# Plain heads of a first attention layer: probabilities divided on ScalarE, outputs feature-major without transposes

## The chip, the cores and the metric

One Trainium2 chip, one core. The metric is the device time of one execution in microseconds (us). The core's engines have queues of their own and meet at semaphores: TensorE (PE, matmuls and transposes into PSUM), VectorE (DVE), ScalarE (ACT), GpSimd (POOL) and SyncE (SP, which issues most DMAs).

## The reference, cut to what matters

Two decoder layers on 256 tokens with 2048 features, all in float32. Layer 0 projects the normalised, modulated input to queries, keys and values of two groups of heads. Eight plain heads (group A, 128 features each) attend causally; with 256 tokens there is a single key block, so the block selection falls away. Four differential heads (group B) subtract two softmax maps. The outputs of all heads go side by side through one output projection.

```python
p = jax.nn.softmax(logits, axis=-1).astype(v.dtype)        # group A: causal over 256 keys
... jnp.einsum('bhqk,bhkd->bhqd', p_own, v_own)
y = jnp.concatenate([merge_heads(ya), merge_heads(yb)], axis=-1)
return y @ w_out
```

For one plain head and one query the output is the sum over keys of exp(score - top) times the value row, divided by the sum of the exponentials. The division may be made on the exponentials or on the output.

## The kernel before

**Weights.** A projection runs in *pairs*: a pair is two blocks of 128 input features by 512 columns of weights for both token tiles (128 tokens each), 12 matmuls in `pair` (L1413). Every float32 weight is split in two parts: ScalarE copies the raw weight to `w_hi` (`hi`, L490), VectorE subtracts that from the raw weight to `w_lo` (`lo`, L837), and three products make up one. There are four buffers of each part (PAIRS), so `hi` of a pair waits until TensorE has used the pair four places back (`pair_used`), `lo` waits for `hi`, and TensorE for `lo`. SP loads raw weights (`weights`, L408) and adaLN tiles (`ada`, L398); VectorE multiplies each adaLN tile by the condition (L841, 128 x 2048), and SP issues further loads in its program's order as tiles are done (`ada_done`).

**Units.** Layer 0 is cut into four *units* u = 0 to 3 of four map rows each: 0 and 1 are the plain heads (kind "A"), 2 and 3 the differential ones ("B"). The projection of unit i takes 24 pairs (three blocks of eight: query, key, value columns), and between these pairs the attention of unit i-1 is worked off. Which step stands behind which pair is written out by hand: the tables AB_PE, AB_ACT and AB_DVE (L141 to L143) give, for each engine, a step's place counted from the pair AB_LATER[i] (L158: 5 for i = 1, 1 for i = 2). On each engine the step stands behind that pair's own work, so an engine that waits in a step also holds back the pairs behind it.

**Steps of a plain unit before.** `scores` (PE) puts scores with the causal mask into banks 4 to 6; the first token tile has 128 keys, the second 256. `tops` (VectorE, L1002 to L1010) takes the row maxima. `exps` (ScalarE, L594) writes eight pieces of exponentials to `probs` (128 and 256 columns for each of four heads) with their sums in `den`. `recip` (VectorE, L1020) inverts the sums. `pT01` and `pT23` (PE, L1411) transpose the exponentials, three blocks of 128 x 128 a head, into banks 7 and 6, and `copy0` to `copy3` bring them back to `probs`, heads 0 and 2 by ScalarE (L602), heads 1 and 3 by VectorE (L1083). The transposes of heads 2 and 3 wait for the copies of heads 0 and 1, whose banks they use (`pT_act`, `pT_dve`). `out` (PE, L1558 to L1561) multiplies with the transposed exponentials stationary and the values moving, so outputs come with tokens in rows. `y` (VectorE, L1104) divides them by the sums; `yT` (PE, 8 transposes) turns them to features in rows in banks 6 and 7, and `hi`/`lo` of the tables (L619, L1111) split that into `hT_hi` and `hT_lo` for the output projection. `q_transposes` and `k_transposes` (L1494, L1503) serve the next unit in banks 4, 5 and 6, 7; rotary work (`ab_rope`, L984) stands on VectorE behind pairs 11 and 19.

Of the kernel before, what the change touches and what calls it, by code (L numbers as in the profile page):

```python
# [34 lines left out]
P = 128  # L35
# [103 lines left out]


AB_PE = {0: "scores", 4: "pT01", 6: "pT23", 8: "out", 11: "yT"}  # L141
AB_ACT = {4: "exps", 8: "copy0", 10: "copy2", 12: "norm", 15: "hi"}
AB_DVE = {4: "tops", 5: "recip", 8: "copy1", 10: "copy3", 12: "y", 15: "lo"}  # L143

TAIL_PE = {0: "scores", 4: "pT01", 6: "out", 9: "yT"}
TAIL_ACT = {4: "exps", 8: "copy0", 10: "norm", 13: "hi"}
# [40 lines left out]
def kernel_program(nc, T):  # L187
# [31 lines left out]
    with ExitStack() as ctx:  # L219
# [143 lines left out]
        scaled_act = sem("c_probs_scaled_act")  # L363
        scaled_dve = sem("c_probs_scaled_dve")
        rden_done = sem("c_rden_done")
        w_done = sem("w_done")
        pT_done = sem("pT_done")
        pT_act = sem("pT_copied_act")
# [114 lines left out]
        def _(act):  # L483
# [101 lines left out]
            def exps(u, scale, pr, c=False):  # L585
# [10 lines left out]
                                                    accum_out=den[:, t, h:h + 1])  # L596
                last.then_inc(probs_done, 1)

            def copy_pT(dst, done, b=7):

                act.wait_ge(pT_done, done)
                nc.scalar.activation(dst, bank(b)[:, 0:384], ACT.Copy).then_inc(pT_act, 1)  # L602

            def sub_norm(u):

                act.wait_ge(o_done, u + 1)
                act.wait_ge(y_done, u)
                for t in range(TT):
                    for h in range(2):
                        last = nc.scalar.activation(y[:, t, 256 * h:256 * h + 256],  # L610
                                                    ps[:, (4 + t) * 512 + 256 * h:(4 + t) * 512 + 256 * h + 256],
                                                    ACT.Square, accum_out=ssq[:, 4 + 2 * t + h:5 + 2 * t + h])
                last.then_inc(sub_sq, 1)
                act.wait_ge(sub_ms, u - 1)
                nc.scalar.activation(rstd[:, 4:8], ssq[:, 4:8], ACT.Sqrt).then_inc(sub_root, 1)
# [50 lines left out]
            def ab_stage(stage, u, kind):  # L666

                if stage == "exps":
                    exps(u, 128 ** -0.5, probs)
                if stage == "copy0":  # L670
                    copy_pT(probs[:, 0, :], heads_before(u, kind) + 1)
                if stage == "copy2" and kind == "A":
                    copy_pT(probs[:, 2, :], heads_before(u, kind) + 3)
                if stage == "norm" and kind == "B":
                    sub_norm(u)
                if stage == "hi":
                    y_hi(u, 4 * u, 4, 6)

            def ab(i, prev):
# [150 lines left out]
        def _(dve):  # L830
# [251 lines left out]
                dve.wait_ge(pT_done, done)  # L1082
                nc.vector.tensor_copy(dst, bank(b)[:, 0:384]).then_inc(pT_dve, 1)  # L1083

            def y_out(u, kind):

                dve.wait_ge(o_done, u + 1)
                if kind == "B":
                    dve.wait_ge(sub_sq, u - 1)
                    nc.vector.tensor_scalar(ssq[:, 4:8], ssq[:, 4:8], 1.0 / 256, SUBLN_EPS, ALU.mult, ALU.add).then_inc(sub_ms, 1)  # L1090
                    dve.wait_ge(sub_root, u - 1)
                    nc.vector.reciprocal(rstd[:, 4:8], rstd[:, 4:8])
                    dve.drain()
                    nc.vector.tensor_scalar(rstd[:, 4:8], rstd[:, 4:8], 1.0 - LAMBDA_INIT, None, ALU.mult)
                    dve.drain()
                    for t in range(TT):
                        for h in range(2):
                            last = stt(out=y[:, t, 256 * h:256 * h + 256],
                                       in0=ps[:, (4 + t) * 512 + 256 * h:(4 + t) * 512 + 256 * h + 256],
                                       scalar=rstd[:, 4 + 2 * t + h:5 + 2 * t + h], in1=subln[:, :],  # L1100
                                       op0=ALU.mult, op1=ALU.mult)
                else:
                    for t in range(TT):
                        last = tt(y[:, t, :].rearrange("p (h d) -> p h d", h=4),  # L1104
                                  bank(4 + t).rearrange("p (h d) -> p h d", h=4),
                                  rden[:, 0, t, :].unsqueeze(2).broadcast_to([P, 4, 128]), ALU.mult)
                last.then_inc(y_done, 1)

            def y_lo(u, at, n, b):
# [58 lines left out]
            def ab_stage(stage, u, kind):  # L1168

                B = kind == "B"  # L1170
                if stage == "tops":
                    tops(u, 128 ** -0.5)
                if stage == "recip" and not B:
                    recip(u)
                if stage == "copy1":
                    copy_pT(probs[:, 2 if B else 1, :], heads_before(u, kind) + 2, 6)
                if stage == "copy3" and not B:
                    copy_pT(probs[:, 3, :], heads_before(u, kind) + 4, 6)
                if stage == "y" and not B:
                    y_out(u, kind)  # L1180
                if stage == "lo":
                    y_lo(u, 4 * u, 4, 6)

            def ab(i, prev):
                for n in range(24):
                    lo(*UNIT[i], n)
                    if i == 1 and n in (1, 3):
                        ab_rope(0, n // 2)
                    ab_stage(AB_DVE.get(n - AB_LATER[i]), i - 1, prev)
                    if i == 1 and n == 3:  # L1190
                        dve.wait_ge(lam_exp, 1)
# [12 lines left out]
                    if n == 4:  # L1204
                        ada_behind(*UNIT[i], 5)
                        combine(i - 1)
                    if n == 12:
                        y_out(i - 1, prev)
                    if n not in (5, 11):
                        ada_behind(*UNIT[i], n)  # L1210
                    if n == 12:
                        ada_behind(*UNIT[i], 11)
# [15 lines left out]
            for n in range(32):  # L1228
                lo(AB_OUT, 0, n)
                ab_stage(TAIL_DVE.get(n), 3, "B")  # L1230
                if n == 4:
                    ada_behind(AB_OUT, 0, 4)
                    combine(3)
                if n == 10:
                    y_out(3, "B")
                if n == 16:
                    gate_row(0)
                if n in (17, 19, 27):
                    j = (17, 19, 27).index(n)
                    dve.drain()  # L1240
                    update(j, j % 2, USED_CREDIT + AB_OUT.pair(0, AB_OUT_DONE[j]), 1)
                if n != 4:
                    ada_behind(AB_OUT, 0, n)
# [163 lines left out]
        def _(pe):  # L1407
# [147 lines left out]
            def outputs(pTs, v, o0, o1):  # L1555
# [5 lines left out]
                    last = mm(o1(h), pT[:, 2 * P:3 * P], v(h, 1), start=False, stop=True)  # L1561
                last.then_inc(o_done, 1)

            def y_transposes(u, src, n, b):
                pe.wait_ge(y_done, u + 1)
                for k in range(n):
                    for t in range(TT):
                        last = tr(ps[:, b * 512 + k * SEQ + t * P:b * 512 + k * SEQ + (t + 1) * P],
# [17 lines left out]
            def ab_stage(stage, u, kind):  # L1586
# [8 lines left out]
                if stage == "pT01":  # L1595
                    if B:
                        pe.wait_ge(w_done, u - 1)
                    else:
                        pe.wait_ge(probs_done, u + 1)
                    p_transposes(probs[:, 0, :], 7)  # L1600
                    p_transposes(probs[:, 2 if B else 1, :], 6)
                if stage == "pT23" and not B:
                    pe.wait_ge(pT_act, 2 * u + 1)
                    p_transposes(probs[:, 2, :], 7)
                    pe.wait_ge(pT_dve, 2 * u + 1)
                    p_transposes(probs[:, 3, :], 6)
                if stage == "out":
# [1 line left out]
                    pe.wait_ge(pT_act, done)  # L1609
                    pe.wait_ge(pT_dve, done)  # L1610
                    pe.wait_ge(v_copied, u + 1)
                    d = 256 if B else 128
                    outputs([probs[:, h, :] for h in range(0, 4, 2 if B else 1)],
                            lambda h, t: v_ab[:, t, d * h:d * h + d],
                            lambda h: bank(4)[:, d * h:d * h + d], lambda h: bank(5)[:, d * h:d * h + d])
                if stage == "yT":
                    y_transposes(u, y, 4, 6)

            def ab(i, prev):
                for b in range(3):  # L1620
# [4 lines left out]
                    for p in range(8):  # L1625
# [5 lines left out]
                        if i == 1 and n == AB_K_AT[0]:  # L1631
                            k_transposes(0)
                        if n == AB_Q_AT[i]:
                            q_transposes(i)
                        if n == AB_K_AT[i]:
                            pe.wait_ge(yTl_done, i)
# [252 lines left out]
```

## Time and profile before

| | |
|---|---|
| median of 3 runs | 2211.43 us (2211.43 to 2211.9) |
| profiled execution | 2210.82 us, of which the span from first to last instruction 2209.0 us |
| TensorE busy | 2136.7 us, 97% of the span |
| VectorE busy | 1620.0 us, 73% |
| ScalarE busy | 986.1 us, 45% |
| chain that ended last | PE 83%, VectorE 10%, DMA 3%, ScalarE 3% |
| granted TensorE clock, mean | 0.987 |

Busy shares are means over the whole run; the two plain units take only the stretch from about 150 to 260 us. The timeline gives, for each row, start, duration, engine, line, operation, output and inputs with sizes, and, in brackets, the idle time of that engine just before with what ended it. Matmuls overlap: the cost of one in a stream is the distance from start to start, not its duration. A float32 matmul with two recorded passes counts twice in a row's "x".

### The profile page before, as it was taken

To read this page: it belongs to the slowest core of one execution; us is meant where nothing else is said; L and a number is where in the kernel's file an instruction comes from. 1 tells how busy PE (TensorE), PEld (TensorE's weight loads), DVE (VectorE), ACT (ScalarE), POOL (GpSimd) and SP (SyncE) were. 2 spreads that over 40 slices of the span, in tenths; PEclk is the share of its full clock that TensorE was granted. 3 is DMA by queue.
4 is the path that set the end of the run, shared out by engine and by line. 5 is a ranking of instruction groups with operands and counts; after the bars stand their busy time and mean duration, and the time that the engine had idled before them with its cause. 6 is when DMAs were issued, how large, how long until landed. Compare 5 with 4: busy or idle time off the path is not lost.

```text
span 2209.0 us, 25961 instructions
## 1 busy us (share of the span) xinstructions
PE 2136.7 (97%) x9844; PEld 1755.8 (79%) x9844; DVE 1620.0 (73%) x1681; ACT 986.1 (45%) x1312; POOL 9.4 (0%) x21
## 2 busy tenths in 40 slices
PE   4799999999999999999999999999999999999998
PEld 3578888878888888888887877778888888888886
DVE  6999898988789988777667676686665555455546
ACT  4354444454443344434445456554444344434444
POOL 0000000000000000000000000000000000000000
PEclk7899999999999999999999999999999999999999
DMA  9978879859889999977755533458765555555543
GB/s 395 420 315 313 308 308 375 345 233 363 336 325 369 383 381 379 382 285 289 285 209 233 204 139 125 146 210 323 283 246 191 191 191 190 190 190 190 191 152 152
DMA packets 82557, 593.02 MB, mean 268 GB/s; under 512 B 9424, under 2 KB 9584, under 8 KB 10912
## 3 DMA queue, kind: packets, MB, share of 16 engines
q1 hardware_dynamic: 81216, 587.31, 69.4%
q0 software_dynamic: 1248, 4.44, 0.6%
q8 instruction: 62, 1.02, 0.2%
q14 instruction: 31, 0.25, 0.0%
HBM read 589.62 MB, written 2.10 MB: 268 GB/s over the span
## 4 chain that ended last, share of the span: by engine, by line
PE 83%; DVE 10%; DMA 3%; ACT 3%; DVEq 1%; issue 1%; SPq 0%; ACTq 0%
PE ps L1423 26%; PE ps L1425 26%; PE ps L1424 26%; DVE w_lo L837 3%; DMA ada_raw<-in_ada 2%; PE ps L1411 2%; DVE ada_raw L841 2%; DMA raw<-in_ab_in 1%; PE ps L1451 1%; PE ps L1453 1%; PE ps L1452 1%; ACT w_hi L490 1%; DVE work L981 1%; DVEq L980 0%; ACT ada_raw L594 0%
## 5 line engine op out<-in xcount | busy, mean ns | idle before, releaser
L837 DVE TENSOR_TENSOR w_lo<-raw,w_hi 128x1024 fp32r<-128x1024 f32 x728 | 878.9, 1223 | 409.5 <-ACT w_hi L490 405.2
L490 ACT ACTIVATE w_hi<-raw 128x1024 fp32r<-128x1024 f32 x728 | 762.3, 1059 | 933.8 <-PE ps L1425 753.7
L1423 PE MATMUL ps<-w_hi,xT_hi 128*128 128x512 f32 x1940 | 768.7, 396 | 27.6 <-DVE xT_lo L1141 25.8
L1425 PE MATMUL ps<-w_hi,xT_lo 128*128 128x512 f32 x1940 | 760.0, 392 | 0.0
L1424 PE MATMUL ps<-w_lo,xT_hi 128*128 128x512 f32 x1940 | 759.3, 391 | 0.0
L1423 PEld LDWEIGHTS ps<-w_hi,xT_hi 128*128 128x128 f32 x1940 | 366.7, 189 | 108.3 <-DVE xT_lo L1141 28.0
L1425 PEld LDWEIGHTS ps<-w_hi,xT_lo 128*128 128x128 f32 x1940 | 366.8, 189 | 78.0
L1424 PEld LDWEIGHTS ps<-w_lo,xT_hi 128*128 128x128 f32 x1940 | 367.4, 189 | 74.1
L841 DVE SCALAR_TENSOR_TENSOR ada_raw<-ada_raw,cond 128x2048 f32<-128x2048 f32 x176 | 402.0, 2285 | 8.9 <-DMA ada_raw<-in_ada 7.2
L1423 PE MATMUL ps<-w_hi,hT_hi 128*128 128x512 f32 x896 | 351.5, 392 | 0.1
L1425 PE MATMUL ps<-w_hi,hT_lo 128*128 128x512 f32 x896 | 348.8, 389 | 0.0
L1424 PE MATMUL ps<-w_lo,hT_hi 128*128 128x512 f32 x896 | 348.7, 389 | 0.0
L1423 PEld LDWEIGHTS ps<-w_hi,hT_hi 128*128 128x128 f32 x896 | 168.2, 188 | 36.8 <-issue 1.3
L1425 PEld LDWEIGHTS ps<-w_hi,hT_lo 128*128 128x128 f32 x896 | 168.2, 188 | 35.2
L1424 PEld LDWEIGHTS ps<-w_lo,hT_hi 128*128 128x128 f32 x896 | 168.3, 188 | 34.1
L1411 PE MATMUL ps<-ident,work 128*128 128x128 f32 x440 | 64.1, 281 | 24.3 <-ACT work L637 18.1
L1411 PEld LDWEIGHTS ps<-ident,work 128*128 128x128 f32 x440 | 53.6, 144 | 36.1 <-ACT work L637 18.3
L1262 DVE TENSOR_TENSOR hT_lo<-ps,hT_hi 128x512 f32 (+1 forms) x44 | 30.4, 692 | 66.3 <-ACT hT_hi L734 66.1
L734 ACT ACTIVATE hT_hi<-ps 128x512 f32 (+1 forms) x44 | 26.4, 599 | 91.8 <-PE ps L1411 91.8
L494 ACT ACTIVATE xT_lo<-x 128x512 fp32r<-128x512 f32 x40 | 24.8, 621 | 30.1 <-DVE x L909 22.8
L650 ACT ACTIVATE ps<-ps,mod 128x256 f32<-128x256 f32 x16 | 8.0, 534 | 63.5 <-DVE mod L1161 62.2
L1223 DVE TENSOR_TENSOR x<-x,work 128x1024 f32<-128x1024 f32 x26 | 31.9, 1226 | 1.9
(185 smaller groups left out, 878.2 us busy)
## 6 DMA issues: line engine op xcount, KB each, us to landing
ada_raw<-in_ada SPq DMA_DIRECT2D x176, 1024.0 KB, 6.8
raw<-in_ffn_in SPq DMA_DIRECT2D x176, 1024.0 KB, 5.0
raw<-in_ffn_out SPq DMA_DIRECT2D x88, 1024.0 KB, 5.2
raw<-in_ab_in SPq DMA_DIRECT2D x48, 1024.0 KB, 8.9
raw<-in_swa_in SPq DMA_DIRECT2D x20, 1024.0 KB, 5.1
raw<-in_ab_out SPq DMA_DIRECT2D x16, 1024.0 KB, 7.4
raw<-in_swa_out SPq DMA_DIRECT2D x16, 1024.0 KB, 5.4
spare<-in_ada SPq DMA_DIRECT2D x8, 1024.0 KB, 9.0
```

The costliest lines, as they stand in the source:

```text
L490: nc.scalar.activation(w_hi[:, p % PAIRS, :, :], raw[:, t % RAW, 2 * (p % 2):2 * (p % 2) + 2, :], ACT.Copy).then_inc(hi_ready, 1)
L494: return nc.scalar.activation(squared[:, t, ds(j * NT, NT)], x[:, t, ds(j * NT, NT)], ACT.Square, accum_out=squares[:, t, ds(j, 1)])
L734: nc.scalar.activation(hT_hi[:, ds(2 * j, 2), :], bank(4 + b).rearrange("p (k s) -> p k s", k=2), ACT.Copy).then_inc(hTh_done, 1)
L837: tt(w_lo[:, p % PAIRS, :, :], raw[:, (p // 2) % RAW, 2 * (p % 2):2 * (p % 2) + 2, :], w_hi[:, p % PAIRS, :, :].bitcast(F32), ALU.subtract ...
L841: nc.vector.scalar_tensor_tensor(out=ada_slot[slot], in0=ada_slot[slot], scalar=1.0, in1=cond[:, :], op0=ALU.mult, op1=ALU.mult, accum_out ...
L981: last = tt(dst, dst, tmp, ALU.add)
L1223: tt(xs, xs, upd, ALU.add).then_inc(evacuated, 1)
L1262: tt(hT_lo[:, ds(2 * j, 2), :], bank(4 + b).rearrange("p (k s) -> p k s", k=2), hT_hi[:, ds(2 * j, 2), :].bitcast(F32), ALU.subtract).then ...
L1411: return nc.tensor.transpose(out, in_, ident[:, :])
L1423: mm(out, hi[:, kt, tok], w_hi[:, q % PAIRS, k, :], start=(kt == 2 * ps0), stop=False)
L1424: mm(out, hi[:, kt, tok], w_lo[:, q % PAIRS, k, :], start=False, stop=False)
L1425: last = mm(out, lo[:, kt, tok], w_hi[:, q % PAIRS, k, :], start=False, stop=(kt == 2 * ps1 - 1))
```

## The change

For units 0 and 1, ScalarE divides the exponentials in place right after the sums are inverted (`scale_probs`, eight activations with a scale per row, in place "scale" of AB_ACT: behind `hi` of the pair with number 5 + AB_LATER[i], that is pair 10 in unit 0 and pair 6 in unit 1). The transposes wait for it half by half (`ab_scaled`). The outputs are then computed with the values stationary and the transposed probabilities moving (`outputs_T`), which gives features in rows at once, in banks 4 and 5. The step y on VectorE and the 8 transposes yT go away for these units. The split into hT_hi and hT_lo reads banks 4 and 5 two pairs earlier in ScalarE's and VectorE's order ("hiA", "loA"), and the query transposes into the same banks wait for it.

The core of the diff:

```diff
-AB_ACT = {4: "exps", 8: "copy0", 10: "copy2", 12: "norm", 15: "hi"}
-AB_DVE = {4: "tops", 5: "recip", 8: "copy1", 10: "copy3", 12: "y", 15: "lo"}
+AB_ACT = {4: "exps", 5: "scale", 8: "copy0", 10: "copy2", 12: "norm", 13: "hiA", 15: "hi"}
+AB_DVE = {4: "tops", 5: "recip", 8: "copy1", 10: "copy3", 13: "loA", 15: "lo"}
...
+            def scale_probs(u):
+
+                act.wait_ge(ab_rden, u + 1)
+                for h in range(4):
+                    for t in range(TT):
+                        part = probs[:, h, 128 * t:128 + 256 * t]
+                        last = nc.scalar.activation(part, part, ACT.Copy, scale=rden[:, 0, t, h:h + 1])
+                    if h % 2:
+                        last.then_inc(ab_scaled, 1)
...
+                if stage == "scale" and kind == "A":
+                    scale_probs(u)
...
-                if stage == "hi":
+                if stage == "hiA" and kind == "A":
+                    y_hi(u, 4 * u, 4, 4)
+                if stage == "hi" and kind == "B":
                     y_hi(u, 4 * u, 4, 6)
...
-                else:
-                    for t in range(TT):
-                        last = tt(y[:, t, :].rearrange("p (h d) -> p h d", h=4),
-                                  bank(4 + t).rearrange("p (h d) -> p h d", h=4),
-                                  rden[:, 0, t, :].unsqueeze(2).broadcast_to([P, 4, 128]), ALU.mult)
...
                 if stage == "recip" and not B:
-                    recip(u)
+                    dve.wait_ge(probs_done, u + 1)
+                    nc.vector.reciprocal(rden[:, 0, :, :], den[:, :, :]).then_inc(ab_rden, 1)
...
-                if stage == "y" and not B:
-                    y_out(u, kind)
-                if stage == "lo":
+                if stage == "loA" and not B:
+                    y_lo(u, 4 * u, 4, 4)
+                if stage == "lo" and B:
                     y_lo(u, 4 * u, 4, 6)
...
+            def outputs_T(u):
+
+                for h in range(4):
+                    yT = ps[:, 4 * 512 + h * SEQ:4 * 512 + (h + 1) * SEQ]
+                    mm(yT, v_ab[:, 0, h * P:(h + 1) * P], probs[:, h, 0:SEQ], start=True, stop=False)
+                    last = mm(yT[:, P:SEQ], v_ab[:, 1, h * P:(h + 1) * P], probs[:, h, SEQ:3 * P], start=False, stop=True)
+                last.then_inc(yT_done, 1)
...
-                        pe.wait_ge(probs_done, u + 1)
+                        pe.wait_ge(ab_scaled, 2 * u + 1)
...
                 if stage == "pT23" and not B:
+                    pe.wait_ge(ab_scaled, 2 * u + 2)
                     pe.wait_ge(pT_act, 2 * u + 1)
...
-                if stage == "yT":
+                if stage == "yT" and B:
                     y_transposes(u, y, 4, 6)
...
                         if n == AB_Q_AT[i]:
+                            if prev == "A":
+                                pe.wait_ge(yTl_done, i)
                             q_transposes(i)
```

ScalarE in unit 0: `L490` (`L492` after) is the weight copy `hi` of pairs 10, 11, 12 and so on, L594 (L596) the exponentials, L602 (L614) the copy of a head's transposes, L607 the new divisions. Before:

```order
L594 ACTIVATE gate,den<-ps,negtop 128x256 x4
L490 ACTIVATE w_hi<-raw 128x1024 [waits pair_used,raw_landed1]
L490 ACTIVATE w_hi<-raw 128x1024 [waits pair_used]
L490 ACTIVATE w_hi<-raw 128x1024 [waits pair_used,raw_landed2]
L490 ACTIVATE w_hi<-raw 128x1024 [waits pair_used]
L602 ACTIVATE gate<-ps 128x384 [waits pT_done]
```

After:

```order
L596 ACTIVATE gate,den<-ps,negtop 128x256 x4
L492 ACTIVATE w_hi<-raw 128x1024 [waits pair_used,raw_landed1]
L607 ACTIVATE gate<-gate,rden 128x128 [waits ab_rden_done]
L607 ACTIVATE gate<-gate,rden 128x256
...
L492 ACTIVATE w_hi<-raw 128x1024 [waits pair_used]
L492 ACTIVATE w_hi<-raw 128x1024 [waits pair_used,raw_landed2]
L492 ACTIVATE w_hi<-raw 128x1024 [waits pair_used]
L614 ACTIVATE gate<-ps 128x384 [waits pT_done]
```

The eight divisions (six of them where the dots are) stand between the weight copies of pairs 10 and 11, behind a wait for VectorE's reciprocal.

TensorE in unit 0, without the rows of the weight pairs between (each "..." is one or more pairs): L1411 (L1423 after) are transposes, of probabilities in `gate` and of y or queries in `work`; L1558 to L1561 the outputs before, L1580 and L1581 after. Before:

```order
L1411 MATMUL ps<-ident,gate 128x128 [waits probs_done]
...
L1411 MATMUL ps<-ident,gate 128x128 [waits pT_copied_act]
...
L1411 MATMUL ps<-ident,gate 128x128 [waits pT_copied_dve]
...
L1558 MATMUL ps<-work,gate 128x128 [waits v_copied,pT_copied_dve,pT_copied_act]
...
L1411 MATMUL ps<-ident,work 128x128 [waits y_done]
...
L1411 MATMUL ps<-ident,work 128x128 [waits roped]
```

After:

```order
L1423 MATMUL ps<-ident,gate 128x128 [waits ab_probs_scaled]
...
L1423 MATMUL ps<-ident,gate 128x128 [waits pT_copied_act,ab_probs_scaled]
...
L1423 MATMUL ps<-ident,gate 128x128 [waits pT_copied_dve]
...
L1580 MATMUL ps<-gate,work 128x256 [waits v_copied,pT_copied_dve,pT_copied_act]
L1581 MATMUL ps<-gate,work 128x128
...
L1423 MATMUL ps<-ident,work 128x128 [waits roped,yT_lo_done]
```

The transposes behind `y_done` are gone, the probabilities' transposes wait for the divisions, and the query transposes wait for the residue of the transposed outputs as well.

## Rows read from the trace of the kernel before

**Rows 1.** By stretch: us; busy PE, PEld, DVE, ACT, POOL; clock, DMA, GB/s.

```profile
170.00:180.00 10.00, 8.83 (x43) 7.17 (x42) 10.00 (x11) 3.12 (x4) 0.00 (x0) 1.00 0.68 259
```

**Rows 2.** Waits of TensorE, 100 to 330 us: total, times, longest.

```profile
PE ps L1411 <- DVE gate L1083: 1.2, 1, 1.2
```

**Rows 3.** Timeline of VectorE in unit 0: start, duration, engine, line, operation.

```profile
163.90 0.20 DVE L1020 RECIPROCAL rden<-den 128x8 f32<-128x8 f32 x1
164.16 1.22 DVE L837 TENSOR_TENSOR w_lo<-raw,w_hi 128x1024 fp32r<-128x1024 f32 x1
...
172.03 2.36 DVE L837 TENSOR_TENSOR w_lo<-raw,w_hi 128x1024 fp32r<-128x1024 f32 x2
174.31 0.55 DVE L1083 COPY gate<-ps 128x384 f32<-128x384 f32 x1
...
179.25 0.55 DVE L1083 COPY gate<-ps 128x384 f32<-128x384 f32 x1
...
199.11 1.22 DVE L1111 TENSOR_TENSOR hT_lo<-ps,hT_hi 128x1024 fp32r<-128x1024 f32 x1
```

**Rows 4.** Timeline of ScalarE in unit 0: weight copies of pairs 10 and 11.

```profile
161.63 2.04 ACT L490 ACTIVATE w_hi<-raw 128x1024 fp32r<-128x1024 f32 x2
```

**Rows 5.** Timeline of TensorE in unit 0, pT01 to the query transposes.

```profile
167.11 0.82 PE L1411 MATMUL ps<-ident,gate 128*128 128x128 f32 x6
...
173.25 0.49 PE L1411 MATMUL ps<-ident,gate 128*128 128x128 f32 x3
174.91 0.55 PE L1411 MATMUL ps<-ident,gate 128*128 128x128 f32 x3 [1.17 <-DVE gate L1083]
...
180.75 1.05 PE L1558 MATMUL ps<-work,gate 128*128 128x128 f32 x8
...
183.34 0.48 PE L1423 MATMUL ps<-w_hi,xT_hi 128*128 128x512 f32 x1
...
191.61 1.03 PE L1411 MATMUL ps<-ident,work 128*128 128x128 f32 x8
192.40 0.48 PE L1423 MATMUL ps<-w_hi,xT_hi 128*128 128x512 f32 x1
...
195.22 1.04 PE L1411 MATMUL ps<-ident,work 128*128 128x128 f32 x8
```

**Rows 6.** Timeline in the sliding-window attention: reciprocal, four divisions, next weight copy.

```profile
1276.75 0.20 DVE L1041 RECIPROCAL rden<-den 128x8 f32<-128x8 f32 x1
...
1276.99 1.50 ACT L786 ACTIVATE gate<-gate,rden 128x128 f32<-128x128 f32 x4 [0.51 <-DVE rden L1041]
...
1278.39 1.04 ACT L490 ACTIVATE w_hi<-raw 128x1024 fp32r<-128x1024 f32 x1
```

**Rows 7.** Timeline of VectorE and TensorE in unit 1.

```profile
229.86 0.20 DVE L1020 RECIPROCAL rden<-den 128x8 f32<-128x8 f32 x1
230.13 1.23 DVE L837 TENSOR_TENSOR w_lo<-raw,w_hi 128x1024 fp32r<-128x1024 f32 x1
...
235.76 0.55 DVE L1083 COPY gate<-ps 128x384 f32<-128x384 f32 x1
...
239.21 0.82 PE L1411 MATMUL ps<-ident,gate 128*128 128x128 f32 x6
```

**Rows 8.** Two early TensorE gaps (timeline); the stretches behind them (as rows 1).

```profile
60.26 0.79 PE L1423 MATMUL ps<-w_hi,xT_hi 128*128 128x512 f32 x1 [4.80 <-DVE xT_lo L1141]
...
73.88 0.50 PE L1423 MATMUL ps<-w_hi,xT_hi 128*128 128x512 f32 x1 [2.81 <-DVE xT_lo L1141]
...
60.00:62.00 2.00, 1.75 (x4) 1.46 (x5) 2.00 (x2) 0.00 (x0) 0.00 (x0) 0.50 0.99 414
62.00:64.00 2.00, 2.00 (x6) 1.51 (x6) 2.00 (x4) 0.00 (x0) 0.00 (x0) 0.50 1.01 422
...
74.00:76.00 2.00, 2.00 (x6) 1.54 (x7) 2.00 (x3) 0.00 (x0) 0.00 (x0) 0.65 0.99 414
76.00:78.00 2.00, 2.00 (x6) 1.58 (x5) 2.00 (x4) 0.00 (x0) 0.00 (x0) 0.50 1.02 426
```

More of the change, by code:

```diff
@@ L365, in kernel_program @@
         rden_done = sem("c_rden_done")
+        ab_rden = sem("ab_rden_done")
+        ab_scaled = sem("ab_probs_scaled")
         w_done = sem("w_done")
@@ L604, in sub_norm @@
             def sub_norm(u):
-                act.wait_ge(o_done, u + 1)
-                act.wait_ge(y_done, u)
+                act.wait_ge(o_done, u - 1)
+                if u > 2:
+                    act.wait_ge(y_done, u - 2)
                 for t in range(TT):
@@ L1083, in copy_pT @@
                 nc.vector.tensor_copy(dst, bank(b)[:, 0:384]).then_inc(pT_dve, 1)
[L1085 to L1095, printed above, removed]
-                    for t in range(TT):
[L1097 to L1101, printed above, removed]
-                else:
-                    for t in range(TT):
-                        last = tt(y[:, t, :].rearrange("p (h d) -> p h d", h=4),
-                                  bank(4 + t).rearrange("p (h d) -> p h d", h=4),
-                                  rden[:, 0, t, :].unsqueeze(2).broadcast_to([P, 4, 128]), ALU.mult)
@@ new lines, in y_out @@
+            def y_out(u):
+                dve.wait_ge(o_done, u - 1)
+                dve.wait_ge(sub_sq, u - 1)
+                nc.vector.tensor_scalar(ssq[:, 4:8], ssq[:, 4:8], 1.0 / 256, SUBLN_EPS, ALU.mult, ALU.add).then_inc(sub_ms, 1)
+                dve.wait_ge(sub_root, u - 1)
+                nc.vector.reciprocal(rstd[:, 4:8], rstd[:, 4:8])
+                dve.drain()
+                nc.vector.tensor_scalar(rstd[:, 4:8], rstd[:, 4:8], 1.0 - LAMBDA_INIT, None, ALU.mult)
+                dve.drain()
+                for t in range(TT):
+                    for h in range(2):
+                        last = stt(out=y[:, t, 256 * h:256 * h + 256],
+                                   in0=ps[:, (4 + t) * 512 + 256 * h:(4 + t) * 512 + 256 * h + 256],
+                                   scalar=rstd[:, 4 + 2 * t + h:5 + 2 * t + h], in1=subln[:, :],
+                                   op0=ALU.mult, op1=ALU.mult)
@@ L1207, in ab @@
                     if n == 12:
-                        y_out(i - 1, prev)
+                        y_out(i - 1)
                     if n not in (5, 11):
@@ L1234, in _ @@
                 if n == 10:
-                    y_out(3, "B")
+                    y_out(3)
                 if n == 16:
@@ L1562, in outputs @@
                 last.then_inc(o_done, 1)
+            def outputs_T(u):
[4 more added lines that the diff above has]
+                last.then_inc(yT_done, 1)
             def y_transposes(u, src, n, b):
-                pe.wait_ge(y_done, u + 1)
+                pe.wait_ge(y_done, u - 1)
                 for k in range(n):
@@ L1611, in ab_stage @@
                     pe.wait_ge(v_copied, u + 1)
[L1612 to L1615, printed above, removed]
-                if stage == "yT":
+                    if B:
+                        outputs([probs[:, h, :] for h in (0, 2)], lambda h, t: v_ab[:, t, 256 * h:256 * h + 256],
+                                lambda h: bank(4)[:, 256 * h:256 * h + 256], lambda h: bank(5)[:, 256 * h:256 * h + 256])
+                    else:
+                        outputs_T(u)
+                if stage == "yT" and B:
                     y_transposes(u, y, 4, 6)
```

## The prediction

> **What bounds the kernel now.** I read the table of busy time by stretch first: from about 130 us on TensorE is busy almost without a gap, so a microsecond that it loses is a microsecond of the end, unless TensorE later waits for something that doesn't move with it. In the stretch of the first plain unit, VectorE is full as well (10.00 of 10 us) while TensorE is busy 8.83 and ScalarE 3.12 [rows 1]. The list of waits then says what the missing time was: of the waits of TensorE between 100 and 330 us, the one inside the two changed units is 1.2 us for a copy of transposed probabilities on VectorE, L1083 [rows 2]. The timeline shows the chain behind it. After the reciprocal of the first unit (163.90) VectorE works without idle time: the residue of pair 11 (164.16), the rotary work of the next query block, an adaLN tile, the residues of pairs 12 and 13 (172.03), then the copy (174.31) [rows 3]. The second half of the pT23 transposes starts at 174.91, 0.05 us after that copy ends, with 1.17 us of waiting before it [rows 5]. So in this one place VectorE's queue is the bound and TensorE follows it; everywhere else around the units TensorE leads. That makes the order of work on ScalarE and VectorE matter more here than the work that TensorE is spared.
>
> **What TensorE is spared.** The eight transposes of y of unit 0 hold it from 191.61 to 192.40, 0.79 us; start to start is the cost here, since single matmul records overlap [rows 5]. Unit 1 has the same group, so 2 x 0.79 = 1.58 us go, all of it on the path. The outputs cost nothing either way: before, 12 float32 matmuls of 128 columns, 2.59 us from 180.75 to 183.34 [rows 5]; after, 4 of 256 and 4 of 128, the same 1,536 columns. A matmul's cost here need not be proportional to its columns, so I keep 0.2 us per unit in both directions.
>
> **What VectorE is spared.** Its two divisions of the outputs go, and the reciprocal's drain. Both stood in places where TensorE wasn't waiting, behind the copy of 174.31, so I give them nothing.
>
> **The division on ScalarE.** It stands behind the weight copy of pair 10 (hi, L490) and ahead of that of pair 11, in ScalarE's own order. It waits for the reciprocal, and the reciprocal stands on VectorE behind the residue of pair 10, which needs that same weight copy. So ScalarE sits from the end of hi 10, about 162.7 [rows 4], until the reciprocal at 163.90. What follows is read from the layer's sliding-window attention, which has this form already: reciprocal at 1276.75, first division at 1276.99, four divisions (two of 128 and two of 256 columns) later the next weight copy at 1278.39, so 0.24 us and then 1.40 us for four [rows 6]. Eight are 2.80 us. In unit 0: 163.90 + 0.24 + 2.80 = 166.94 for hi 11, which started at about 162.6 before (two such copies in 2.04 us) [rows 4]. One copy and its handover take some 1.1 us, so residue 11 starts at about 168.04 instead of 164.16 [rows 3]: **3.88 us** of VectorE idle, in the middle of the chain that already bounded TensorE. Since rotary work, tile and residues follow back to back, the copy of 174.31 moves by the same 3.88, and so does the second half of pT23, to 178.8. This term has a lower end of 0, if VectorE made the time up before the copy, for which the rows show no idle place, and an upper end of 4.1, if the eight take twice the 1.50 us for which four keep the engine busy [rows 6].
>
> The Trainium skill would make the division dearer, and it speaks against the move: "ScalarE: Activation LUTs", section Rules for kernel authors, sends plain multiplications to VectorE, and budgets 0.3 us per ACTIVATE and 0.83 ns an element where latency is tight. By that the eight would take 3.7 us (an estimate from that page) against the 2.80 us of the rows, and the end would come 0.9 us later in each unit; I go by the rows.
>
> In unit 1 the same shift arises (229.86 + 0.24 + 2.80 + 1.1 = 234.0 against 230.13, so 3.87), but there is slack: the copy ended at 235.76 + 0.55 = 236.31, and TensorE ran its two groups of three from 239.21 without a wait, the second group at about 239.50 [rows 7]. The copy now ends at 240.18, so TensorE waits some **0.72 us**, with the handover.
>
> **The new waits of TensorE.** pT01 now needs the first half of the divisions: 164.14 + 1.40 = 165.5 against the transposes at 167.11 [rows 5], 1.6 us to spare. pT23's first group needs the second half, 166.9 against 173.25. The copy of the fourth head (179.25 to 179.80 before) stands 0.95 us ahead of the outputs at 180.75 [rows 3, 5], and both shift alike. The query transposes now also wait for the residue of the transposed outputs, since these sit in the same banks; from the end of the outputs to the query transposes of 195.22 lie 11.9 us [rows 5], in which ScalarE needs one copy and VectorE one residue of 1.22 us [rows 3], now behind pair 18's. I cost that at nothing; its cover is four pairs of matmuls, and E below is its price if the cover is gone. The change issues no DMA and moves none in SP's program, but SP issues the next tile and weights when VectorE has done a tile, so in unit 0 these issues come up to 3.9 us later; the weights are wanted some three pairs of matmuls after they land, which hides it, and lost cover would fall under E's price.
>
> **The clock.** TensorE's gap before the second group of pT23 grows from 1.17 us to 1.17 + 3.88 = 5.05 us. The start of the kernel has gaps of that size, and after them the granted clock fell to the lower of its two levels: behind a gap of 2.81 us it was 0.65 and 0.50 in the two stretches of 2 us that follow, so (0.35 + 0.50) x 2 = 1.7 us were lost; behind one of 4.80 us it was 0.50 from the restart at 60.26 to 64, 0.5 x 3.74 = 1.9 us [rows 8]. Behind the 1.17 us it stayed at full speed (1.00 in the row) [rows 1]. The new gap is nearest to 4.80, so **1.9 us**, with 0 and 2.5 as ends: the rows with lower clock all come from the start, where TensorE had idled before.
>
> **The sum.** 3.88 + 1.9 - 1.58 + 0.72 = +4.9 us. The profiled execution took 2210.82 us, 0.6 less than the median; its successor would take 2215.7 and the median 2211.43 + 4.9 = **2216.3**. A measurement of this kernel tells about 0.2% from no change, 4.4 us, so the bound stands at 2215.9, close under my number.
>
> **The rivals.** (B) The stall comes, but the clock holds. For it: the slow stretches of rows 8 stand at the start, where TensorE had idled often. Against: both gaps there are followed by a fall, the shorter one too [rows 8]. Time: 2216.3 - 1.9 = 2214.4, not slower by the bound.
> (C) The division is hidden and only the gain is left. This needs VectorE to catch up 3.9 us between residue 11 and the copy; its ten full microseconds of ten speak against it [rows 1]. Time: 2211.43 - 1.6 = 2209.9, down to 2208.7 if the old 1.17 us of waiting went too. So even the change as meant stays within the bound, and faster by 0.2% has hardly a way to come about.
> (D) ScalarE's divisions cost what the budget of the Trainium skill's page gives; unlikely beside the rows of the very same instruction. As a mechanism of this kernel: each 0.45 us of extra division time per unit moves the same copy by as much, and 0.9 us in each unit gives 2218.1.
> (E) The query transposes wait for the late residue. In unit 1 the residue comes closer to them than in unit 0, since VectorE's chain there ends later against TensorE's. It decides where VectorE comes to that residue later than one residue time before TensorE finishes pair 13; one residue of 1.22 us, and another if it also stands behind a weight residue, gives 2217.5 to 2218.7.
>
> **How the numbers follow.** Forecast 0.52, B 0.17, C 0.08, D 0.05, E 0.13, other 0.05. The forecast's own spread (outputs and clock, about 1 us either way) puts some 0.31 above the bound and 0.21 under it. Slower: 0.31 + D 0.05 + E 0.13 + 0.02 = 0.51. Same: 0.21 + B 0.17 + C 0.07 + 0.02 = 0.47. Faster: 0.02. The range goes from under B, 2212.8, to above E, 2219.0; C and some of the rest stay out. The forecast's own range is 2215.0 to 2217.5.
>
> **What would show it.** Right: in the profile after, about 3.9 us of idle time on VectorE ahead of the residue behind the reciprocal, in both units, released by a weight copy on ScalarE; a wait of TensorE of about 5 us for the copy in unit 0 and of under 1 us in unit 1; a stretch of some 3 to 4 us at the lower clock behind the first; 16 records fewer of transposes of work. Wrong: a VectorE wait there of under 2 us, a full clock behind the gap, or a wait at the query transposes. If the time fell, the chain of rows 3 was not what TensorE followed.

## The result and the profile after

The changed kernel takes 2215.55 us (median of 21 executions, 2213.45 to 2217.21), the kernel before 2211.24 us beside it: a ratio of 1.002, interval 1.0014 to 1.0026. That is 4.3 us more, where the forecast was 4.9. The interval leaves out no change, but it reaches over the 0.2% (4.4 us) that the prediction named as its bound, so whether the change counts as slower by that bound stays as open as the prediction had it (chances of 0.51 and 0.47). Times here and below are medians of like executions; one of 3086.38 us at a mean granted clock of 0.657, of the changed kernel in its second series of eleven, is left out. The page's busy times, over a span of 2211.7 us, hardly differ from those of before (over 2209.0 us); the 16 operations more on ScalarE are the divisions:

```profile
PE 2137.2 (97%) x9812; PEld 1755.1 (79%) x9812; DVE 1617.4 (73%) x1677; ACT 990.9 (45%) x1328; POOL 9.4 (0%) x21
```

The table of busy time by stretch, for the ten microseconds of [rows 1] and then for four stretches of 2 us in unit 0 (columns as there):

```profile
170.00:180.00 10.00, 5.05 (x22) 4.06 (x21) 9.64 (x12) 2.50 (x3) 0.00 (x0) 0.90 0.36 128
176.00:178.00 2.00, 0.00 (x0) 0.00 (x0) 2.00 (x3) 0.00 (x0) 0.00 (x0) 1.00 0.76 221
178.00:180.00 2.00, 1.80 (x6) 1.61 (x7) 2.00 (x2) 0.00 (x0) 0.00 (x0) 0.50 1.01 414
180.00:182.00 2.00, 2.00 (x7) 1.54 (x7) 2.00 (x4) 0.00 (x0) 0.00 (x0) 0.65 1.03 418
182.00:184.00 2.00, 2.00 (x11) 1.65 (x10) 2.00 (x3) 0.93 (x1) 0.00 (x0) 1.00 1.00 328
```

TensorE fell from 8.83 us of work in those ten to 5.05, while VectorE stayed all but full: 9.64. From the restart on TensorE has the lower of its two clock levels for a while (0.50, then 0.65 as a mean over a stretch), which it never had in this place before.

The waits of TensorE between 100 and 330 us, which answer to [rows 2], then those of VectorE for weight copies between 150 and 280 us, before (L837) and after (L854); the figures are total, times, longest:

```profile
PE ps L1423 <- DVE gate L1100: 5.4, 2, 5.0
...
DVE w_lo L837 <- ACT w_hi L490: 9.9, 7, 2.1
...
DVE w_lo L854 <- ACT w_hi L492: 17.5, 9, 3.9
```

The one wait of 1.2 us for a copy of transposed probabilities has become two, of 5.0 and 0.5, and VectorE waits 7.6 us longer for weight copies, 3.8 a unit. The timeline shows where they come from. ScalarE and VectorE in unit 0 (they answer to [rows 3, 4]):

```profile
161.15 1.09 ACT L492 ACTIVATE w_hi<-raw 128x1024 fp32r<-128x1024 f32 x1
163.65 2.88 ACT L607 ACTIVATE gate<-gate,rden 128x128 f32<-128x128 f32 x8 [1.41 <-DVE rden L1186]
166.44 2.94 ACT L492 ACTIVATE w_hi<-raw 128x1024 fp32r<-128x1024 f32 x3
...
163.42 0.20 DVE L1186 RECIPROCAL rden<-den 128x8 f32<-128x8 f32 x1
167.51 1.23 DVE L854 TENSOR_TENSOR w_lo<-raw,w_hi 128x1024 fp32r<-128x1024 f32 x1 [3.90 <-ACT w_hi L492]
...
177.59 0.55 DVE L1100 COPY gate<-ps 128x384 f32<-128x384 f32 x1
```

ScalarE idles 1.41 us for the reciprocal, divides from 163.65 to 166.44, and only then makes the weight copy for which VectorE has been idle since 163.6: 3.90 us. From the reciprocal to the copy VectorE now takes 14.17 us (163.42 to 177.59) instead of 10.41 [rows 3], 3.76 more, so next to nothing of the stall was made up on the way. TensorE in unit 0 (to be read against [rows 5]):

```profile
172.76 0.49 PE L1423 MATMUL ps<-ident,gate 128*128 128x128 f32 x3
178.20 0.90 PE L1423 MATMUL ps<-ident,gate 128*128 128x128 f32 x3 [4.95 <-DVE gate L1100]
...
185.53 0.59 PE L1580 MATMUL ps<-gate,work 128*128 128x256 f32 x2
...
188.07 0.48 PE L1435 MATMUL ps<-w_hi,xT_hi 128*128 128x512 f32 x1
...
199.05 1.03 PE L1423 MATMUL ps<-ident,work 128*128 128x128 f32 x8
```

These starts split the unit into pieces, each against the same piece of [rows 5]:

| piece of unit 0 | before | after | difference |
|---|---|---|---|
| wait before the second group of pT23 | 1.17 | 4.95 | +3.78 |
| second group of pT23 to the outputs (two pairs, at lower clock after) | 5.84 | 7.33 | +1.49 |
| outputs | 2.59 | 2.54 | -0.05 |
| end of outputs to query transposes (yT is gone) | 11.88 | 10.98 | -0.90 |
| sum | | | +4.32 |

From the first matmul of unit 0's scores to that of unit 1's, the trace after takes 70.27 us (152.36 to 222.63) and the trace before 65.97 (152.83 to 218.80): 4.30 more, so the four pieces are the whole difference. Unit 1 has a wait of 0.50 us and loses its eight transposes, and its stage is 0.31 us shorter. Together that is 4.0 us in this execution. The rest of the program does the same work in both kernels, and its stages scatter by half a microsecond or more between executions. In this pair of traces the rest came out 1.3 us shorter after the change (0.47 of it ahead of unit 0, 0.76 in the stage of unit 2), so the two spans differ by 2.7 us only; the 4.3 is the difference of the medians.

### The profile page after: what moved, and what is told of

Same layout as the page of the kernel before. It is cut to its first block, busy times and chain, and to the rows that moved or that the text cites. A ratio compares the mean times of both kernels' runs of the same rounds, so it can differ in the third digit from the quotient of the medians.

```text
span 2211.7 us, 25910 instructions
## 1 busy us (share of the span) xinstructions
PE 2137.2 (97%) x9812; PEld 1755.1 (79%) x9812; DVE 1617.4 (73%) x1677; ACT 990.9 (45%) x1328; POOL 9.4 (0%) x21
## 4 chain that ended last, share of the span: by engine, by line
PE 80%; DVE 11%; DMA 3%; ACT 3%; DVEq 1%; issue 1%; SPq 0%; ACTq 0%
PE ps L1435 25%; PE ps L1437 25%; PE ps L1436 25%; DVE w_lo L854 3%; DVE ada_raw L858 3%; DMA ada_raw<-in_ada 2%; PE ps L1423 2%; DMA raw<-in_ab_in 1%; ACT w_hi L492 1%; PE ps L1463 1%; PE ps L1465 1%; PE ps L1464 1%; ACT gate L596 1%; DVE work L998 1%; DVEq L997 1%
## 5 line engine op out<-in xcount | busy, mean ns | idle before, releaser
L854 DVE TENSOR_TENSOR w_lo<-raw,w_hi 128x1024 fp32r<-128x1024 f32 x728 | 879.3, 1223 | 415.0 <-ACT w_hi L492 411.3
L492 ACT ACTIVATE w_hi<-raw 128x1024 fp32r<-128x1024 f32 x728 | 761.8, 1059 | 930.8 <-PE ps L1437 743.3
L1423 PE MATMUL ps<-ident,work 128*128 128x128 f32 x424 | 61.8, 280 | 23.1 <-ACT work L650 16.9
L1423 PEld LDWEIGHTS ps<-ident,work 128*128 128x128 f32 x424 | 51.6, 143 | 34.7 <-ACT work L650 17.3
```

The source lines that it names most:

```text
L492: nc.scalar.activation(w_hi[:, p % PAIRS, :, :], raw[:, t % RAW, 2 * (p % 2):2 * (p % 2) + 2, :], ACT.Copy).then_inc(hi_ready, 1)
L854: tt(w_lo[:, p % PAIRS, :, :], raw[:, (p // 2) % RAW, 2 * (p % 2):2 * (p % 2) + 2, :], w_hi[:, p % PAIRS, :, :].bitcast(F32), ALU.subtract ...
L1423: return nc.tensor.transpose(out, in_, ident[:, :])
```

## The experiments

The theory: ScalarE holds back the next weight copy by 3.9 us, VectorE's full chain carries that to the copy, TensorE waits, and its clock falls behind the gap. "Stage" is the distance between the first matmuls of two units' scores; unit 0's was 65.97 us before and 70.27 after.

### One weight copy later

```diff
-AB_ACT = {4: "exps", 5: "scale", 8: "copy0", ...
+AB_ACT = {4: "exps", 6: "scale", 8: "copy0", ...
```

> The kernel after, with the division on ScalarE one place later: behind the weight copies of pairs 11 (unit 0) and 7 (unit 1), not ahead of them. Theory (the division's place holds back the weight copy, VectorE idles 3.9 us and TensorE follows): VectorE's idle time ahead of that residue falls from 3.9 us to under 0.3, TensorE's waits for the copy fall from 5.0 to about 1.2 us in unit 0 and from 0.5 to 0 in unit 1, the clock stays at full, and only the spared transposes are left: 1.6 to 1.8 us below the kernel before, about 2209.5, 6 us below the kernel after. Rival (the outputs with stationary values or the query transposes' new wait cost the time): no more than 1 us below the kernel after, 2214.5 or more.

Measured: 2207.87 us against 2210.89 for the kernel before, ratio 0.9988 (0.9979 to 0.9997). ScalarE in unit 0, VectorE's reciprocal with the residue behind it, and then TensorE's second group of pT23:

```profile
161.13 2.04 ACT L492 ACTIVATE w_hi<-raw 128x1024 fp32r<-128x1024 f32 x2
163.63 2.89 ACT L607 ACTIVATE gate<-gate,rden 128x128 f32<-128x128 f32 x8 [0.46 <-DVE rden L1186]
166.42 1.99 ACT L492 ACTIVATE w_hi<-raw 128x1024 fp32r<-128x1024 f32 x2
...
163.40 0.20 DVE L1186 RECIPROCAL rden<-den 128x8 f32<-128x8 f32 x1
163.51 1.18 DVE L854 TENSOR_TENSOR w_lo<-raw,w_hi 128x1024 fp32r<-128x1024 f32 x1
...
174.14 0.55 PE L1423 MATMUL ps<-ident,gate 128*128 128x128 f32 x3 [0.90 <-DVE gate L1100]
```

The two weight copies now run back to back as in [rows 4], and the divisions start where they did in the changed kernel (163.63 against 163.65), since they wait for the same reciprocal; only what stands behind them has changed. VectorE's residue of pair 11 starts at 163.51, right behind its reciprocal, the rotary work and an adaLN tile cover the divisions, and TensorE waits 0.90 us in unit 0 and nothing in unit 1, at full clock. One digit in a table took the kernel from 4.3 us above the one before to 3.0 below it. That is more than the expectation had; the trace has 1.23 us less than before in unit 0's stage (the transposes, and 0.27 us less waiting) and 1.03 us less in unit 1's, 2.3 in all, and the rest is within the interval.

### The division without its gain

The kernel before, with the same eight divisions in the same place; the step y becomes a plain copy, and outputs and transposes stay as they were.

```diff
-AB_ACT = {4: "exps", 8: "copy0", ...
+AB_ACT = {4: "exps", 5: "scale", 8: "copy0", ...
...
-                        last = tt(y[:, t, :].rearrange("p (h d) -> p h d", h=4),
...
+                        last = nc.vector.tensor_copy(y[:, t, :], bank(4 + t))
```

> The kernel before, with one part of the change alone: ScalarE divides the probabilities at the same place as in the kernel after, while outputs with tokens in rows and the eight transposes stay, and VectorE's division of the outputs is a plain copy. Theory: the whole loss without the gain, 3.9 us of stall, 1.7 us of lower clock and 0.5 to 0.7 us in unit 1, so 6.1 to 6.3 us above the kernel before, about 2217.4. Rival (the loss comes from the form of the outputs or their new waits): within 1 us of the kernel before.

Measured: 2216.79 us against 2210.89, ratio 1.0026 (1.0015 to 1.0036). TensorE's second group (line numbers are this kernel's):

```profile
177.98 0.90 PE L1424 MATMUL ps<-ident,gate 128*128 128x128 f32 x3 [4.93 <-DVE gate L1097]
```

and the stretches around it:

```profile
176.00:178.00 2.00, 0.02 (x1) 0.03 (x1) 2.00 (x4) 0.00 (x0) 0.00 (x0) 0.89 0.87 254
178.00:180.00 2.00, 2.00 (x7) 1.71 (x8) 2.00 (x1) 0.00 (x0) 0.00 (x0) 0.50 0.98 410
180.00:182.00 2.00, 2.00 (x8) 1.64 (x7) 2.00 (x4) 0.00 (x0) 0.00 (x0) 0.76 1.04 430
```

The division in that place costs 5.9 us by itself, with the same wait and the same fall of the clock. The 4.3 of the whole change are 1.6 less by the medians, and 2.1 by the stages of the two traces (0.88 in unit 0, 1.24 in unit 1); the kernel of this experiment still has the two groups of transposes, 0.90 us each by the table above.

### The gap filled

Twenty matmuls of 512 columns whose result nobody reads stand between the two groups of pT23 of unit 0, where TensorE would wait. The chain of ScalarE and VectorE is untouched.

```diff
                     p_transposes(probs[:, 2, :], 7)
+                    if u == 0:
+                        for _ in range(20):
+                            mm(bank(4), xT_hi[:, 0, 0:P], xT_hi[:, 0:2, :].rearrange("p k s -> p (k s)"), start=True, stop=True)
                     pe.wait_ge(pT_dve, 2 * u + 1)
```

> The kernel after, with 20 further matmuls of 512 columns on TensorE in unit 0 between the two groups of pT23, into a bank that nothing reads; they take 20 x 0.227 = 4.5 us inside the wait of 5.0 us. Theory (part of the loss is the lower clock behind the gap): the wait shrinks to about 0.5 us, the end of the wait doesn't move, the granted clock stays at full behind it, and the end comes 1.6 us earlier than in the kernel after, about 2213.9. Rival (the clock costs nothing, or falls for another reason): same time as the kernel after, or later by the matmuls' own time.

Measured: 2214.70 us, ratio 1.002 (1.0011 to 1.0029). The second group starts as late as without the matmuls, 25.83 us after the unit's first matmul against 25.84, but the clock is 1.00 all through, and unit 0's stage is 68.78 us, 1.49 less than that of the changed kernel. The medians, which are from two occasions, give only 0.85 us, or 0.50 when each is taken against the kernel before beside it, and the scatter could hide the rest of the 1.6 expected; so both kernels ran once more on one chip.

> The changed kernel unaltered, to stand on the same chip beside the next three. Theory: 1.002 of the kernel before, some 4.3 us above it, with the same trace as the first time (4.95 us of waiting of TensorE for the copy in unit 0, half clock behind it, 0.50 us in unit 1).

> The same kernel as e3_gap_filled, now on the same chip as the changed kernel: twenty 512-column matmuls of zero use fill the gap of unit 0. Its trace put unit 0's stage 1.49 us below that of the changed kernel, while its time, taken on another occasion, was only 0.85 us below. Theory (the lost clock costs some 1.5 us, and the end follows): 1.2 to 1.8 us below the changed kernel timed beside it. Rival (the clock costs the end less than the stage, because something later makes it up): 0.3 to 0.9 us below it.

Measured: the changed kernel 2215.82 us, ratio 1.0023 (1.0013 to 1.0032); with the gap filled 2214.16 us, ratio 1.0015 (1.0006 to 1.0024); the kernel before 2210.55 us. The stretches behind the gap, first of the changed kernel:

```profile
176.00:178.00 2.00, 0.00 (x0) 0.00 (x0) 2.00 (x2) 0.00 (x0) 0.00 (x0) 0.50 0.47 115
178.00:180.00 2.00, 1.34 (x5) 1.24 (x6) 2.00 (x3) 0.00 (x0) 0.00 (x0) 0.50 1.01 426
180.00:182.00 2.00, 2.00 (x6) 1.52 (x6) 2.00 (x4) 0.00 (x0) 0.00 (x0) 0.50 0.99 414
182.00:184.00 2.00, 2.00 (x9) 1.62 (x8) 2.00 (x3) 0.08 (x1) 0.00 (x0) 0.83 1.04 401
```

and with the gap filled:

```profile
178.00:180.00 2.00, 1.65 (x10) 1.41 (x10) 2.00 (x2) 0.00 (x0) 0.00 (x0) 1.00 1.03 430
180.00:182.00 2.00, 2.00 (x11) 1.63 (x10) 2.00 (x4) 0.00 (x0) 0.00 (x0) 1.00 1.00 422
```

The difference is 1.66 us side by side, and unit 0's stage is 1.87 us shorter in this pair of traces (68.81 against 70.68): the lower clock is a cost of its own, behind the wait, and its size changes with the execution. From the second group of pT23 to the outputs the changed kernel took 7.33 us the first time and 7.74 (178.66 to 186.40) the second, 1.49 and 1.90 more than before. Not all of it reaches the end every time: in the profiled execution of the second pair TensorE came to unit 1 2.15 us earlier (221.35 against 223.50) and then waited 1.60 us there instead of 0.57, since VectorE's copy there ended only 0.71 us earlier (it started at 243.64 against 244.35). Over units 0 and 1 that trace is 0.14 us shorter (143.12 against 143.26), the first pair's 0.93 (141.84 against 142.77). So the cost in unit 0's stage is shown in both pairs, and what of it reaches the end, 0.5 to 1.7 us by the medians, is less certain.

### Half of the divisions moved

```diff
-AB_ACT = {4: "exps", 5: "scale", 8: "copy0", ...
+AB_ACT = {4: "exps", 5: "scale", 6: "scale2", 8: "copy0", ...
...
-                    scale_probs(u)
+                    scale_probs(u, (0, 1))
+                if stage == "scale2" and kind == "A":
+                    scale_probs(u, (2, 3))
```

> Half of the cause: the divisions of heads 0 and 1 stay where the change puts them, those of heads 2 and 3 stand one weight copy later. Theory (every us of division ahead of the next weight copy is a us of VectorE's chain, and of TensorE's wait): VectorE waits 0.24 + 1.40 + 1.1 less the idle time of its handover, some 2.5 us instead of 3.90, in both units; TensorE's wait in unit 0 falls by 1.4 us to some 3.5, that of unit 1 from 0.50 to nothing; the time is 1.4 + 0.5 = 1.9 us below the changed kernel timed beside it, another 0.2 to 1.5 lower if the shorter gap costs less clock. Rival (what counts is that ScalarE waits for the reciprocal at all, not how long the divisions are): VectorE's wait stays near 3.5 us and the time within 0.5 us of the changed kernel.

Measured: 2213.14 us, ratio 1.0008 (0.9999 to 1.0017), 2.7 us below the changed kernel timed beside it. VectorE, then TensorE, in unit 0:

```profile
166.05 1.22 DVE L856 TENSOR_TENSOR w_lo<-raw,w_hi 128x1024 fp32r<-128x1024 f32 x1 [2.51 <-ACT w_hi L492]
...
176.74 0.90 PE L1425 MATMUL ps<-ident,gate 128*128 128x128 f32 x3 [3.56 <-DVE gate L1102]
```

and the stretches from the restart on:

```profile
176.00:178.00 2.00, 1.26 (x5) 1.17 (x6) 2.00 (x3) 0.00 (x0) 0.00 (x0) 0.68 0.95 393
178.00:180.00 2.00, 2.00 (x7) 1.52 (x6) 2.00 (x4) 0.00 (x0) 0.00 (x0) 0.50 1.02 426
```

The stall is 2.51 us, the wait 3.56 us and gone in unit 1, each as the theory had it: 1.4 us of division less in front, 1.4 us of TensorE's wait less. The rival, that ScalarE's waiting counts rather than its work, is out. The clock still falls behind the shorter gap. The time came down 0.8 us further than the 1.9 of the theory. Most of that stands in the traces: units 0 and 1 together take 140.81 us against 143.26 in the changed kernel beside it, 2.45 less, since the second group of pT23 to the outputs takes 7.47 us instead of 7.74 and unit 1 is 0.77 us shorter instead of the 0.50 expected. The rest is within the interval.

### Without the division

> The divisions on ScalarE are left out, so the outputs of the plain heads come undivided; the outputs stay feature-major and without transposes. It gives the time that a division hidden without any cost would give. Theory (the division one pair later is already as good as hidden): no VectorE wait over 2.2 us in the two units, a TensorE wait of at most 1.2 us in unit 0 as before, none in unit 1; the time is within 0.4 us of the kernel with the division one pair later, so 2.6 to 3.4 us below the kernel before and 7 to 8 below the changed kernel. Rival (ScalarE's 2.8 us a unit cost something further on even there): over 0.8 us below that, 3.8 us or more below the kernel before.

Measured: 2208.13 us, ratio 0.999 (0.9981 to 0.9999), 2.4 us below the kernel before, a little less than the 2.6 to 3.4 expected. VectorE's longest wait for a weight copy is 2.1 us and TensorE's in unit 0 is 0.92, as in the kernel with the divisions one pair later, which stood 3.0 below its kernel before. The stages of units 0 and 1 agree as well: 64.78 and 71.78 us here, 64.74 and 71.78 there. So in that place sixteen divisions, 5.6 us of ScalarE's time, cost nothing that can be measured, and the kernel with all of the arithmetic is as fast as the one without.

### The copy earlier as well

To the first experiment this adds that VectorE copies the second head's transposes one residue earlier in units 0 and 1.

```diff
-AB_DVE = {4: "tops", 5: "recip", 8: "copy1", ...
+AB_DVE = {4: "tops", 5: "recip", 7: "copy1A", 8: "copy1", ...
...
```

> As the first one, and in the two plain units VectorE copies the second head's transposes one pair earlier, behind the residue of pair 12 (unit 0) or 8 (unit 1) and not 13 or 9. Theory (TensorE follows VectorE's queue up to that copy, in the kernel before too): the old wait of 1.2 us falls to about 0.2, and the end comes 2.6 to 2.9 us below the kernel before, about 2208.4. Rival (another engine's copy is late behind it): no better than the first one.

Measured: 2207.74 us, ratio 0.9985 (0.9976 to 0.9994). TensorE's transposes of pT23 in unit 0:

```profile
172.64 0.82 PE L1423 MATMUL ps<-ident,gate 128*128 128x128 f32 x6
```

Both groups stand in one row, without a wait between them, and the unit's stage is 0.74 us shorter than in the first experiment. A part comes back at the outputs, which now start 0.10 us behind the end of the fourth head's copy and 6.39 us after the start of the transposes, against 6.12 us in unit 1. The medians are 0.1 us apart: a gain of that size can't be told from none here, so the rival is not ruled out by the time. This and the first experiment stand below both kernels: 0.15 and 0.12% below the kernel before, with intervals that leave out no change.

## Where the prediction was right and where it was off

**The chain was right.** The wait of VectorE (3.90 us, put at 3.88), the releaser and the place are those of the prediction, and the experiments that moved the divisions moved the wait by what was taken away in front of it. Rival B is out, since the clock fell to 0.50 behind the gap. Rival C, a division that hides, is what the first experiment made true and the change didn't.

**One thing spared was misplaced.** The prediction has the reciprocal's drain behind the copy, where it would count for nothing. It stood ahead of it, on the chain: before, residue 11 starts 0.26 us after the reciprocal's start (163.90 to 164.16 in [rows 3]), in the first experiment 0.11 (163.40 to 163.51). That 0.15 us is part of the 0.27 by which TensorE's wait there is shorter than before.

**TensorE's wait** grew by 3.78 us, put at 3.88. The copy moved by 3.76.

**The clock** was put at 1.9 us, from the gap of 4.80 us [rows 8]; the two profiled executions have 1.49 and 1.90, the filled gap takes away 0.5 to 0.85 and 1.66 by the medians. So 1.9 is within what happens, but at its upper end, and of all terms this is the one that was mis-sized most, by up to 0.4 us in the traces. The prediction's doubt, that the rows with lower clock all come from the start, holds for the rows it shows and not for the trace: the trace of before has such a stretch at 466.68 as well (last section).

**Unit 1** was put at 0.72 us of waiting and had 0.50. The slack of [rows 7] was used as described:

```profile
237.79 1.23 DVE L854 TENSOR_TENSOR w_lo<-raw,w_hi 128x1024 fp32r<-128x1024 f32 x1 [3.90 <-ACT w_hi L492]
...
244.02 0.55 PE L1423 MATMUL ps<-ident,gate 128*128 128x128 f32 x3 [0.50 <-DVE gate L1100]
```

A stall of 3.90 us on VectorE in both units, and 3.78 us more of waiting on TensorE in the one against 0.50 in the other: a stall costs its length less the slack behind it.

**The transposes** were put at 0.79 us a unit; without them the way from the outputs to the query transposes is 0.90 us shorter in unit 0. The pair behind a group of transposes takes 2.82 us (192.40 to 195.22 in [rows 5]), a quarter of the four undisturbed pairs after 2.745 (10.98 / 4), so leaving the group also gives back most of a tenth of a microsecond behind it. The page's groups show sixteen of these records fewer, 440 before and:

```profile
L1423 PE MATMUL ps<-ident,work 128*128 128x128 f32 x424 | 61.8, 280 | 23.1 <-ACT work L650 16.9
```

**The outputs** were put at nothing and gave 0.05 us a unit.

**The divisions.** Eight take 2.79 us from start to start (163.65 to 166.44), put at 2.80, so rival D is out. The Trainium skill's budget ("ScalarE: Activation LUTs", Rules for kernel authors) would have them at 3.7 (an estimate from that page). The same page, in its section What ACT_TABLE_LOAD costs, gives 280 ns and 0.833 ns an element for an ACTIVATE with one [128,1] pointer operand and lets back-to-back ACTIVATEs overlap by about 93 ns; by that the eight come to some 2.78 us (an estimate from that page), which agrees with the trace.

**The query transposes** wait for nothing new: rival E is out. In unit 1 its margin is small, as the prediction feared. VectorE's residue of the outputs ends at 262.33 and the transposes start at 263.39, 1.06 us later:

```profile
261.11 1.22 DVE L1122 TENSOR_TENSOR hT_lo<-ps,hT_hi 128x1024 fp32r<-128x1024 f32 x1
...
263.39 1.03 PE L1423 MATMUL ps<-ident,work 128*128 128x128 f32 x8
```

**The sum.** No errors cancelled: every term leaned a little to the slow side, by the first trace the wait 0.1 us, the clock 0.4, unit 1's wait 0.2, the transposes 0.2 over both units, the outputs 0.1, so 1.0 in all, and the pieces add up to some 3.9 instead of 4.9. The medians, 2215.55 against 2211.24, lie between, 4.3 apart.

## What to carry to other kernels

Work that is handed to an engine with spare time still has a place in that engine's queue, and what stands behind it there waits for the new work and for everything that this work waits for. Before giving a half-idle engine a step, look for the one thing behind it that a full engine needs next, and put the step behind that: here one entry in a table was worth some 7 us. The waits of 3.6 to 5 us that followed on TensorE in this case cost twice, once for themselves and once for the clock behind them.

## What the runs showed of the hardware

In the midst of a program that keeps TensorE busy 97% of the time, one gap can be enough to lower its clock. In the plain units, behind waits of 4.95, 4.93 and 3.56 us, the granted clock was 0.50 for some 3 to 4 us of work and cost 1.4 to 1.9 us (the second group with its two pairs takes 5.84 us in [rows 5]; 7.33 and 7.74 in the changed kernel, 7.25 and 7.47 in the two experiments); behind waits of 1.60, 1.17 and 0.90 us, and where matmuls filled the gap, it stayed at 1.00. The row of single matmuls shows both levels behind the gap of the changed kernel: 0.63 us each from 179.32, 0.39 us each from 181.68, with starts 0.43 and 0.23 us apart:

```profile
180.18 0.63 PE L1435 MATMUL ps<-w_hi,xT_hi 128*128 128x512 f32 x1
180.60 0.63 PE L1436 MATMUL ps<-w_lo,xT_hi 128*128 128x512 f32 x1
...
181.68 0.39 PE L1436 MATMUL ps<-w_lo,xT_hi 128*128 128x512 f32 x1
181.91 0.39 PE L1437 MATMUL ps<-w_hi,xT_lo 128*128 128x512 f32 x1
```

The length of a wait alone doesn't tell whether the clock falls. Later in the program TensorE waits 1.8 us ahead of sixteen transposes, at several places of the same form. In the trace of before the clock fell behind the first of them (0.61 in the 2 us from 466.68) and held behind the second (1.00), and the sixteen transposes took 3.28 and 1.97 us:

```profile
466.68 3.28 PE L1411 MATMUL ps<-ident,work 128*128 128x128 f32 x16 [1.80 <-DVE work L897]
...
1205.35 1.97 PE L1411 MATMUL ps<-ident,work 128*128 128x128 f32 x16 [1.79 <-DVE work L897]
```

In the first trace of the changed kernel it held at the first (1.00 from 469.53) and fell at the second (0.67 from 1208.14). Nor does a fall always cost time: where it held, TensorE waited 1.28 us more behind the transposes, and where it fell in these two traces that wait was gone or 0.18 us. The stretch that has both places, from the first scores of unit 3 to those of the sliding-window attention, took 900.48 us with one fall (before) and 900.49 with none (the second trace of the changed kernel). Falls in other places do add to the scatter: in the profiled executions with half of the divisions moved and with the copy earlier, the clock also fell behind waits of 0.8 and 1.17 us in the sliding-window attention, where it held in the other traces. From its first scores to the end these two took 942.4 us, the others 940.8 to 941.2, and each is the longest of its eleven.
